# Two engines' orders in the merged stage: a chunk's rest ahead of the weights' low parts on GpSimd, the copy of decays ahead of the gates on VectorE

## The diff under test

On GpSimd `add_rest(n)` goes from the end of the slot of part 4 to its start, ahead of a `split` in the same slot. On VectorE `choose(n, 0)` goes ahead of `gated(n - 1)` in part 0. Nothing else differs.

```diff
@@ gpsimd, slot loop
                 if slot in (5, 7, 9, 11, 13):
                     select_rows((slot - 5) // 2)
                 n, part = part_of(slot)
+                if part == 4:
+                    add_rest(n)
                 if part == 0:
                     scale_x(n)
                     keep_state(n)
...
                 if slot % 4 == 3:
                     split(slot // 4 * 2 + 3)
-                if part == 4:
-                    add_rest(n)
@@ vector, scan
                 if part == 0:
-                    if n:
-                        gated(n - 1)
-                    else:
+                    if not n:
...
                     choose(n, 0)
+                    if n:
+                        gated(n - 1)
                 elif part == 1:
```

## The computation

```python
h = rms_norm(x, norm_in[layer])
proj = h @ w_in[layer]
...
y_diag = jnp.einsum('bclsge,bcsgep->bclgep', cb[..., None] * lmat, xc)
states = jnp.einsum('bcsgn,bcsgep->bcgepn', bc, decay_to_end[..., None] * xc)
...
y_off = jnp.einsum('bclgn,bcgepn->bclgep', cc, states_in) * jnp.exp(acum)[..., None]
...
y = y_fwd + y_bwd + d_skip.astype(f32)[:, None] * xs
y = y.reshape(bsz, s_len, D_SSD) * jax.nn.silu(z.astype(f32))
return rms_norm(y, norm_ssd)
```

## Baseline

| what | before |
|---|---|
| time, median of 3 runs | 3777.7 us (3772.68 to 3778.43) |
| the profiled execution's own time | 3769.54 us |
| its span | 3767.9 us |
| mean granted clock of TensorE | 0.975 |
| PE busy | 3584.6 us (95%) |
| DVE (VectorE) busy | 2170.3 us (58%) |
| ACT (ScalarE) busy | 1443.3 us (38%) |
| POOL (GpSimd) busy | 1415.9 us (38%) |
| DVE line 1405 (first of `gated`) idle for POOL line 921 (`add_rest`) | 96.0 us, 10 times |

### Its profile

The page is one execution under the profiler, slowest core; times in us unless marked ns, Lnnn a source line. Parts: engine busy times, 40 slices in busy tenths (PEclk is TensorE's granted clock), DMA queues, the critical chain, the costliest instruction groups (busy, mean ns, idle before and its releaser), DMA issues. The chain is left out here.

```text
span 3767.9 us, 57770 instructions
## 1 busy us (share of the span) xinstructions
PE 3584.6 (95%) x20917; PEld 2817.9 (75%) x20917; DVE 2170.3 (58%) x4542; ACT 1443.3 (38%) x3718; POOL 1415.9 (38%) x1290
## 2 busy tenths in 40 slices
PE   6999999999988998999899997999999996999998
PEld 5888887887766676776667775777777774888887
DVE  2383065228347633764356635888888885655554
ACT  3123122312211133233322245877888874222222
POOL 4444444445245544454445553432432332000000
PEclk9999999999999998999989998999999998999999
DMA  4434333423156546433444435554544544444442
GB/s 161 170 107 134 132 127 107 129 84 99 68 188 215 169 142 207 131 121 114 163 158 134 135 118 133 136 139 130 140 121 119 138 121 153 153 158 158 158 158 102
DMA packets 366544, 520.82 MB, mean 138 GB/s; under 512 B 22923, under 2 KB 252883, under 8 KB 364243
## 3 DMA queue, kind: packets, MB, share of 16 engines
q1 hardware_dynamic: 329747, 402.14, 34.0%
q0 software_dynamic: 27072, 94.39, 8.4%
q10 hardware_dynamic: 9472, 20.97, 1.6%
HBM read 333.52 MB, written 183.89 MB: 137 GB/s over the span
## 5 line engine op out<-in xcount | busy, mean ns | idle before, releaser
L1801 ACT ACTIVATE attn_p_sb<-attn_p_sb,attn_o_sb 128x256 f32<-128x256 f32 (+1 forms) x1152 | 534.9, 466 | 183.4 <-DVE attn_o_sb L1835 177.9
L1835 DVE CUSTOM_DVE_ANT_0 attn_p_sb<-attn_s_ps,attn_mask 128x256 f32<-128x256 f32 (+1 forms) x1152 | 368.8, 377 | 43.4 <-PE attn_s_ps L1734 43.4
L1080 PE MATMUL late_out<-h_hi,late_w_hi 128*128 128x512 f32 x1152 | 339.9, 438 | 31.9 <-issue 18.4
L870 POOL TENSOR_TENSOR late_w_lo<-late_w_raw,late_w_hi 128x512 fp32r<-128x512 f32 x144 | 192.0, 1334 | 397.7 <-ACT late_w_hi L1217 396.3
L1625 POOL COPY attn_q_apart<-attn_q 128x128 f32<-128x128 f32 (+2 forms) x256 | 137.5, 537 | 523.4 <-PE attn_s_ps L1734 517.2
L287 POOL TENSOR_TENSOR front_w_hi<-front_w_raw,one 128x1024 fp32r<-128x1024 f32 x80 | 153.0, 1913 | 471.9 <-PE front_out L582 466.6
L1080 PEld LDWEIGHTS late_out<-h_hi,late_w_hi 128*128 128x128 f32 x1152 | 221.9, 195 | 127.8 <-issue 72.9
L476 DVE SCALAR_TENSOR_TENSOR front_acc<-front_chan,front_consts,front_acc 128x1024 f32<-128x1024 f32 (+2 forms) x144 | 296.6, 2060 | 5.1
L1080 PE MATMUL late_out<-h_hi,late_w_lo 128*128 128x512 f32 x1152 | 287.2, 392 | 0.0
L1080 PE MATMUL late_out<-h_lo,late_w_hi 128*128 128x512 f32 x1152 | 284.5, 389 | 0.0
L1747 PE MATMUL attn_pt_ps<-ident,attn_p_sb 128*128 128x128 f32 x1920 | 278.3, 282 | 0.5 <-ACT attn_p_sb L1801 0.4
(11 more groups left out here) (218 smaller groups left out, 7007.6 us busy)
## 6 DMA issues: line engine op xcount, KB each, us to landing
front_w_raw<-w_in POOLq DMA_DIRECT2D x84, 512.0 KB, 4.2
output_parts<-s_o SPq DMA_DIRECT2D x24, 1584.0 KB, 6.5
late_w_raw<-w_in POOLq DMA_DIRECT2D x144, 256.0 KB, 3.9
s_o<-attn_o_sb SPq DMA_DIRECT2D x128, 264.0 KB, 3.1
late_xb<-s_xb SPq DMA_DIRECT2D x48, 640.0 KB, 6.2
s_zs<-front_stage SPq DMA_DIRECT2D x48, 256.0 KB, 2.1
s_v<-front_stage SPq DMA_DIRECT2D x48, 256.0 KB, 2.0
s_states<-late_state SPq DMA_DIRECT2D x24, 512.0 KB, 4.6
```

What stands on the lines that cost most here:

```text
L870: nc.gpsimd.tensor_tensor(w_lo[w % 3][:, k, :], w_raw[:, piece, :, :], w_hi[w % 3][:, k, :].bitcast(F32), ALU.subtract).then_inc(sem["l_w_ ...
L1080: last = nc.tensor.matmul(out[u][:, :], w[s][:, k, :], h[:, k, half], start=first, stop=h is h_lo and k == KT - 1)
L1801: last = nc.scalar.activation(cut, cut, ACT.Exp, scale=-1.0, bias=o_sb[g // 4 % ring][:, g % 4, h, VW:OW], accum_out=o_sb[g // 4 % ring][: ...
L1835: last = nc.vector.tensor_tensor_reduce(out=p_sb[g % 4][:, h, 0:width], in0=s_ps[g % 2][h][:, 0:width], in1=mask[:, step.pattern.strip(ste ...
```

## Expected

TensorE was taken to have the most to do in the merged stage, standing still only where other engines come late. 4.84 + 5 + 2 x 2.5 = about 15 us, from 3777.7 to 3763 us, range 3750 to 3777 us.

## Timing with the edit

Change in run time: +0.46%.

The changed kernel takes 3794.22 us (median of 6 runs, 3790.01 to 3801.14) against 3777.7 us (6 runs, 3772.68 to 3781.81); the ratio is 1.0046, with a 95% interval of 1.0033 to 1.0059. I had forecast 3763 us.

What follows compares the result with a forecast made beforehand.

Steps and rivals of the forecast that it cites:

- two waits of TensorE for the copy of decays: Merged stage, scan chunks: 4.84 us in the first place, and one of two 10.0 us in the second stretch, counted 5 us.
- the 2.5 us of clock: About each of two places: granted clock 0.89 over 30 us loses 3.3 us, counted 2.5 as part falls on idle time.
- the two waits of about 5 us: TensorE's second stretch: 10.0 us, two times; one counted as 5 us, the other read as ScalarE waiting for weights, which stays.
- only earlier, in time that it idles: GpSimd's moved sums, 2.40 us twice: not shorter, only earlier, in time that GpSimd idles.
- The forecast's own way to the other side: Split behind up to 4.8 us of sums delays weights, ScalarE, TensorE: 2 us in 12 chunks, about 3787 us; slower 0.10.
- one half of the chain: VectorE, merged stage: copy of new decays no longer behind the gates, whose 18.24 us idle made TensorE wait 4.84 us.

## Afterwards

### Why the prediction was wrong

**The cause.** GpSimd's earlier adds (`add_rest`, two instructions) run beside the last two instructions of VectorE's rotary turn (`rotate`, line 1305), which then wait inside their own execution. These stand in front of VectorE's product of decays and scores (line 1374), and TensorE's diagonal (line 1147, 32 matmuls) needs that product. Behind four of the 24 chunks TensorE waited 3.3 us for it instead of 0.67, and the slot (a fifth of a chunk's work) became 5.8 to 7.4 us longer, 27.7 us in all, more than the 20.1 us that the change saves elsewhere. With the adds put back in these four chunks alone the kernel took 3766.17 us, where the changed kernel took 3794.22; with the adds left early and the product taken out from behind the waiting instructions it took 3744.32 us. The kernel before took 3779.72 us on the chip of these two.

**The gain was there, and larger than forecast.** The prediction counted two waits of TensorE for the copy of decays, about 15 us with the clock. The traces show three places that the change mends, 20.1 us: waits of 4.84, 4.85 and 5.15 us went, and their slots became 6.3, 6.0 and 7.8 us shorter, so the 2.5 us of clock that the prediction put on each was about right. Of the two waits of about 5 us in the stretch from 1760 to 1900 us it took one for a wait of ScalarE for weights; both were copies behind the gates. The gain was a third above its 15 us, and this is not what turned the result.

**The step that failed: "only earlier, in time that it idles".** The prediction put the moved adds at nothing: GpSimd had idled 14.64 us in front of the split, so two adds of 2.40 us seemed free there. They cost the 27.7 us. Idle time of one engine says nothing of what it meets on another. The adds read two operands from SBUF, and so does the last step of the rotary turn, line 1305. In the forward scan line 1305 took longer than 1.5 us 30 times in the kernel before and 31 times in the changed one (0.68 us undisturbed), and every one of these 61 ended 0.54 to 0.56 us after the end of an elementwise instruction of GpSimd. The rows of the changed kernel, by line (minimum, median and maximum in ns), show who is exposed:

```profile
L1301 DVE TENSOR_TENSOR late_stage<-late_out,late_table x96: 672/681/693, 1083.9 to 2169.9; 128x512 f32<-128x512 f32 x96
L1305 DVE TENSOR_TENSOR late_stage<-late_a_turned,late_stage x96: 677/1059/4930, 1085.2 to 2172.8; 128x512 f32<-128x512 f32 x96
```

Line 1301, the step before in the turn, has the same shape and nearly the same minimum, but reads one operand from PSUM, and never took more than 693 ns, though an elementwise instruction of GpSimd ran beside it in 55 of its 96 executions. In the Trainium skill, the page "SBUF — State Buffer", section "Who interferes with whom", says that a VectorE instruction with two SBUF inputs contends with a GpSimd instruction that reads SBUF. Its section "Summary: rules for kernel authors" says that the second of the two to issue blocks fully until the first finishes. The traces agree with the contention, by the 0.55 us behind each end and by the 693 ns of the line that reads PSUM; with the rule of the second one they agree in slot 29, and not everywhere, as the last section shows.

**Why four chunks and not all.** In half of the chunks no split stands in the slot of part 4, so no order there changed. In chunks 0, 8, 16 and 20 the adds now come between two splits (of slots 27 and 28 in chunk 0), and fall on the end of a k or q unit, where the second half of the turn stands in front of the product. In chunks 4 and 12 the unit before is a gate column, without a turn, and no diagonal is late. In the six others (3, 7, 11, 15, 19 and 23) either a gate column or only the first half of the turn stands there (line 1296, which reads PSUM and never took more than 693 ns), and the slot behind them lost nothing either.

**What a wait of 3.3 us costs.** In slot 29, the one behind chunk 0, TensorE waited 3.30 us in front of the diagonal, 2.63 us longer than before, and the slot took 7.33 us longer. The granted clock in the 20 us about it was 0.74, where the kernel before had 1.00; first the window of the kernel before, then that of the changed one:

```profile
1305.00:1320.00 15.00, 14.33 (x77) 10.94 (x76) 9.10 (x12) 5.28 (x8) 11.31 (x6) 1.00 0.41 127
...
1310.00:1330.00 20.00, 16.70 (x70) 13.53 (x69) 9.53 (x10) 5.18 (x8) 9.90 (x7) 0.74 0.32 98
```

(busy us of PE, PEld, DVE, ACT, POOL, then granted clock, DMA share and GB/s). With the two levels of 2.4 and 1.2 GHz, 0.74 is about half of the stretch at the lower one. The rows behind the wait show it: the 32 matmuls of the diagonal took 5.84 us instead of 3.76, the decays 0.79 instead of 0.49, the first eight matmuls of the unit 3.78 instead of 2.14. The wait is little more than a third of the loss. The prediction had put 2.5 us of clock on a wait of 5 us; here the clock took 4.7 us beside 2.6 us of added wait.

**The forecast's own way to the other side named another mechanism.** It had the late split send weights late, with ScalarE and TensorE waiting, to 3787 us. The size was near, by chance: with the split as late, and only the product moved ahead of the turn, none of the four slots lost anything.

**VectorE's half was counted as part of the gain.** The copy ahead of the gates was to take away one half of the chain. But with GpSimd's half alone (3786.08 us) the three places already gained 6.9, 6.6 and 7.8 us; VectorE's half added nothing there. Alone it took 3784.56 us, ratio 1.0015 with an interval of 1.0000 to 1.0029. The traces show why it can cost: the gates, and behind them ScalarE's norm, come later by the copy. In chunk 3 the norm's last instruction (line 1251, the activation) starts at 1394.99 us in the kernel before and at 1409.26 us in the changed one, 1.66 us more than the 12.61 us by which TensorE is late there. ScalarE's next weights are late by as much, so the following load is issued at 1419.33 us instead of 1405.00, and TensorE's decays wait 4.34 us for the copy in slot 42, the fourth of chunk 3, where they waited 2.46. That slot became 2.7 us longer; with VectorE's half alone it was 2.6 us longer, with GpSimd's half alone no longer at all. So weights do come late and cost a little, as the prediction feared, but behind the gates and not behind the adds. The times of the two halves, each about 0.15% above the kernel before with intervals that reach no change, don't settle how the 0.46% divides between them; the four slots do settle where the main loss is.

**What stays open.** Of the other slots that changed, the one 2.8 us longer (slot 96) belongs to VectorE's half, like slot 42. Slot 59, 3.6 us longer, was so with either half alone (5.7 and 4.2 us), and slots 122 and 119 (+3.5 and -5.4 us) changed with neither alone; the cause of these three was not sought. Slot 129, one of the four, kept 3.1 of its 7.4 us with the adds back in their old place, so that part is not shown to be the adds'. That line 1305 waits for GpSimd's adds rests on the times of end in the traces and on the kernels that moved the adds or the product; a kernel in which the adds stand early but read no SBUF was not tried.

### What to carry to other kernels

Before an elementwise instruction of GpSimd is moved into its idle time, look at what VectorE does in that stretch: here two instructions of VectorE with two SBUF operands took 5.02 us beside GpSimd's adds instead of 2.39, and the wait showed as a longer duration, not as idle time, so compare a line's minimum with its maximum. Put what TensorE needs next ahead of such an instruction on VectorE: here that was worth about 50 us against the changed kernel (3744.32 against 3794.22), part of it in three slots that had waited in the kernel before too. And price a wait of TensorE with the clock behind it: 2.6 us of wait became 7.3 us.

### What the runs showed of the hardware that I had not expected

One instruction of VectorE can wait for two of GpSimd's. In the changed kernel the second half of line 1305 took 4.93 us (0.68 undisturbed) where it began at 1618.83 us, with GpSimd's issue of a load, and ended at 1623.76, 0.56 us behind the second of the elementwise instructions that followed. It began 0.60 us ahead of the first of them, so here the one that began first did not go first, and no run tells why; whether the issue of the load had a part in it is not shown. The timeline of the changed kernel, 1612 to 1628 us (the 5.98 us are two instructions of line 1305):

```profile
1617.78 5.98 DVE L1305 TENSOR_TENSOR late_stage<-late_a_turned,late_stage 128x512 f32<-128x512 f32 x2
...
1618.64 0.76 POOL L859 DMA_DIRECT2D late_w_raw<-w_in  x1 [0.29 <-POOL late_w_lo L870]
...
1619.43 1.92 POOL L903 TENSOR_TENSOR late_scaled<-late_xb,table 128x1024 f32<-128x1024 f32 x1
...
1621.29 1.91 POOL L893 TENSOR_TENSOR late_state<-late_state,table 128x1024 f32<-128x1024 f32 x1
```

VectorE's gates (line 1408, also two SBUF operands) met the same two lines of GpSimd in another chunk, at 1449.84 us, and took 4.30 us, where the longest in the kernel before was 1.68.
